# Decoder layer on eight cores: six staging buffers for the input weights, the first block's products row by row, sines ahead of the conversions

## The edit

- The input weights have six staging buffers instead of three; the three new ones lie in tiles that are written later. The first six rows are asked for without a wait.
- The norm's weight comes from the host as 128 x 8, instead of being rearranged by the transfer.
- The x blocks 0 and 1 are asked for after row 2, blocks 2 and 3 after row 5, and the second chunk of the turned x after three conversions of VectorE, not at the start.
- TensorE makes the first four products of block 0 row by row into four banks, each row as soon as it is converted; gate and latent query follow as before.
- ScalarE makes the first sines ahead of the conversions; the sums of squares of blocks 0 and 1 come between its second and third conversion, those of 2 and 3, the square root and those of 4 and 5 behind the conversions.

```diff
--- before.py
+++ after.py
@@ -77,7 +77,7 @@
     before = din("before", [128, 8])
     amask = din("amask", [128, 8 * 128])
     rope_inv = din("rope_inv", [128, 80])
-    pre_mix_norm = din("pre_mix_norm", [D])
+    pre_mix_norm = din("pre_mix_norm", [128, 8])
     w_in = din("w_in", [D, INC])
     ret_gn_w = din("ret_gn_w", [512])
     mla_q_norm = din("mla_q_norm", [384])
@@ -193,7 +193,8 @@
     krst = A.bf(4 * 96)
     cqn = A.bf(384)
     ckv_f32 = ckvnT.bitcast(F32)
-    stg0 = [ckv_f32[:, i * INC:(i + 1) * INC] for i in range(3)]
+    NST0 = 6
+    stg0 = [ckv_f32[:, i * INC:(i + 1) * INC] for i in range(3)] + [t.bitcast(F32)[:, 0:INC] for t in (cqnT, KT_A, retT)]
     w_in_src = w_in.rearrange("(k p) n -> p k n", p=128)
     dk4 = dk.rearrange("p (a s h) -> p a s h", a=2, s=4)
     gg3 = gg.rearrange("p (a h) -> p a h", a=2)
@@ -206,7 +207,7 @@
     NB = NBLK
 
     d_misc, d_pos = sem("d_misc"), sem("d_pos")
-    d_w0 = [sem("d_w0_%d" % i) for i in range(3)]
+    d_w0 = [sem("d_w0_%d" % i) for i in range(NST0)]
     d_xT = [sem("d_xT%d" % i) for i in range(2)]
     d_x = [sem("d_x%d" % i) for i in range(2)]
     g_const, a_const, v_const, a_w, v_w, v_pos = sem("g_const"), sem("a_const"), sem("v_const"), sem("a_w"), sem("v_w"), sem("v_pos")
@@ -231,18 +232,21 @@
 
     def sp_stage1(e):
         e.dma_start(out=inv80, in_=rope_inv).then_inc(d_misc, 16)
-        e.dma_start(out=pmn, in_=pre_mix_norm.rearrange("(k p) -> p k", p=128), allow_slow_non_contiguous=True).then_inc(d_misc, 16)
+        e.dma_start(out=pmn, in_=pre_mix_norm).then_inc(d_misc, 16)
         e.dma_start(out=che, in_=chunk_end).then_inc(d_misc, 16)
         e.dma_start(out=bef, in_=before).then_inc(d_misc, 16)
         e.dma_start(out=pos_i, in_=pos_all).then_inc(d_pos, 16)
         for k in range(8):
-            if k >= 3:
-                j = k - 3
+            if k >= NST0:
+                j = k - NST0
                 e.wait_ge(a_w if j % 2 == 0 else v_w, j // 2 + 1)
-            e.dma_start(out=stg0[k % 3], in_=w_in_src[:, k, :]).then_inc(d_w0[k % 3], 16)
-            if k < 2:
-                e.dma_start(out=XS[k], in_=x_all[k * 128:(k + 1) * 128, :]).then_inc(d_x[k], 16)
-        for n in range(2, NB):
+            e.dma_start(out=stg0[k % NST0], in_=w_in_src[:, k, :]).then_inc(d_w0[k % NST0], 16)
+            if k in (2, 5):
+                for n in (0, 1) if k == 2 else (2, 3):
+                    if n >= 2:
+                        e.wait_ge(a_sx, n - 1)
+                    e.dma_start(out=XS[n % 2], in_=x_all[n * 128:(n + 1) * 128, :]).then_inc(d_x[n % 2], 16)
+        for n in range(4, NB):
             e.wait_ge(a_sx, n - 1)
             e.dma_start(out=XS[n % 2], in_=x_all[n * 128:(n + 1) * 128, :]).then_inc(d_x[n % 2], 16)
 
@@ -381,11 +385,22 @@
                 ins = e.transpose(out=t6[:, h * 128:(h + 1) * 128], in_=ro[:, h * 128:(h + 1) * 128], identity=ident)
             ins.then_inc(p_tro, 1)
 
-        e.wait_ge(a_w, 4)
-        e.wait_ge(v_w, 4)
+
+        e.wait_ge(d_xT[0], 16)
+        for kc in range(8):
+            e.wait_ge(a_w if kc % 2 == 0 else v_w, kc // 2 + 1)
+            for b, (c0, ncols) in enumerate(((512, 512), (1024, 512), (2432, 288), (0, 512))):
+                ins = e.matmul(banks[b][:, 0:ncols], lhsT=XT[0][:, kc, 0:128], rhs=w_in3[:, kc, c0:c0 + ncols], start=(kc == 0), stop=(kc == 7))
+                if kc == 7:
+                    ins.then_inc((p_rk, p_rv, p_ck, p_rq)[b], 1)
+        e.wait_ge(v_rk, 1)
+        proj(0, 1536, 512, banks[0]).then_inc(p_rg, 1)
+        e.wait_ge(v_ve, 1)
+        proj(0, 2048, 384, banks[1]).then_inc(p_cq, 1)
         for n in range(NB):
             c, s = n // 4, n % 4
-            project(n)
+            if n >= 1:
+                project(n)
             if n >= 1:
                 update(n - 1)
             if s == 0 and c >= 1:
@@ -432,15 +447,18 @@
             e.wait_ge(v_st, c + 1)
             e.activation(out=xsd[:, 4 * c:4 * c + 4], in_=xv[:, 4 * c:4 * c + 4], func=AF.Sqrt).then_inc(a_sd, 1)
 
-        for n in range(2):
+        tables(0)
+        for k in range(0, 8, 2):
+            if k == 4:
+                squares(0)
+                squares(1)
+            e.wait_ge(d_w0[k % NST0], 16 * (k // NST0 + 1))
+            e.activation(out=w_in3[:, k, :], in_=stg0[k % NST0], func=AF.Copy, scale=pmn[:, k:k + 1]).then_inc(a_w, 1)
+        for n in range(2, 4):
             squares(n)
-        for k in range(0, 8, 2):
-            e.wait_ge(d_w0[k % 3], 16 * (k // 3 + 1))
-            e.activation(out=w_in3[:, k, :], in_=stg0[k % 3], func=AF.Copy, scale=pmn[:, k:k + 1]).then_inc(a_w, 1)
-        for n in range(2, 6):
+        deviation(0)
+        for n in range(4, 6):
             squares(n)
-        tables(0)
-        deviation(0)
         for n in range(NB):
             c, s = n // 4, n % 4
             if s == 2 and c >= 1:
@@ -566,8 +584,8 @@
             e.tensor_tensor(out=Rst, in0=Tt, in1=banks[4], op=ALU.add).then_inc(v_R, 1)
 
         for k in range(1, 8, 2):
-            e.wait_ge(d_w0[k % 3], 16 * (k // 3 + 1))
-            e.tensor_scalar(out=w_in3[:, k, :], in0=stg0[k % 3], scalar1=pmn[:, k:k + 1], scalar2=None, op0=ALU.mult).then_inc(v_w, 1)
+            e.wait_ge(d_w0[k % NST0], 16 * (k // NST0 + 1))
+            e.tensor_scalar(out=w_in3[:, k, :], in0=stg0[k % NST0], scalar1=pmn[:, k:k + 1], scalar2=None, op0=ALU.mult).then_inc(v_w, 1)
         row_stats(0)
         row_scale(0)
         for n in range(NB):
@@ -635,8 +653,7 @@
 
     def pool_stage1(e):
         cg.e = e
-        for c in range(2):
-            e.dma_start(out=XT[c], in_=x_turned[c]).then_inc(d_xT[c], 16)
+        e.dma_start(out=XT[0], in_=x_turned[0]).then_inc(d_xT[0], 16)
         cg.mark(e.memset(ones_t, 1.0))
         cg.mark(e.memset(epsc, EPS))
         for h in range(4):
@@ -706,6 +723,8 @@
             e.tensor_tensor(out=ro, in0=yn, in1=SGT[c % 2], op=ALU.mult).then_inc(g_ro, 1)
 
         turns(0)
+        e.wait_ge(v_w, 3)
+        e.dma_start(out=XT[1], in_=x_turned[1]).then_inc(d_xT[1], 16)
         turns(1)
         for n in range(NB):
             c, s = n // 4, n % 4
@@ -1568,6 +1587,7 @@
     wnames = ["pre_mix_norm", "w_in", "ret_gn_w", "mla_q_norm", "w_uq", "mla_kv_norm", "w_ukv", "w_o", "post_mix_norm",
               "pre_ffn_norm", "w_gate", "w_up", "w_down", "post_ffn_norm", "w_ple_proj", "ple_norm", "w_ple_gate", "b_ple_gate"]
     W = {n: np.ascontiguousarray(np.asarray(inputs[n], dtype=np.float32)[0]) for n in wnames}
+    W["pre_mix_norm"] = np.ascontiguousarray(W["pre_mix_norm"].reshape(8, 128).T)
     if "nc" not in _NC_CACHE:
         _NC_CACHE["nc"] = build_program()
     nc = _NC_CACHE["nc"]
```

## The computation

```python
def token_mixer(xn, positions, w_in, ...):
    proj = xn @ w_in                      # 2720 columns
    rq, rk, rv, rg, cq, ckv, kr = split(proj, 512, 512, 512, 512, 384, 256, 32)
    rq = rope(rq.reshape(shp), positions)
    rk = rope(rk.reshape(shp), positions) * (RET_HEAD_DIM ** -0.5)
    ry = retention_chunkwise(rq, rk, rv.reshape(shp))
    ret_out = jax.nn.silu(rg) * head_groupnorm(ry, ret_gn_w)
    ...                                   # latent attention from cq, ckv, kr
    return jnp.concatenate([ret_out, mla_out], axis=-1) @ w_o

xn = rmsnorm(h, pre_mix_norm)
h = h + rmsnorm(token_mixer(xn, ...), post_mix_norm)
...                                       # SwiGLU and the per-layer input embedding
```

## Baseline

| what | value |
|---|---|
| time, median of 3 runs | 1866.86 us (1863.76 to 1985.44) |
| profiled execution | 1865.08 us |
| its span, slowest core (cores 1854.0 to 1863.1) | 1863.1 us |
| TensorE matmul busy | 1610.6 us (86%) |
| ScalarE busy | 985.6 us (53%) |
| VectorE busy | 762.0 us (41%) |
| input weights, 8 transfers of 1360.0 KB, issue to landing | 14.6 us (median) |
| turned x, 16 transfers of 1024.0 KB | 8.9 us (median) |

### One profiled run, no edit

How to read it: one execution, slowest core, us unless ns; L and a number is a source line. 1 busy time by engine, 2 the same in 40 slices (tenths; PEclk the granted TensorE clock), 3 DMA queues, 4 the chain that set the end, 5 groups by cost and what they waited for, 6 DMA issues and landing times. The chain is left out here.

```text
span 1863.1 us, 39002 instructions; the slowest of 8 cores (1854.0 to 1863.1 us)
## 1 busy us (share of the span) xinstructions
PE 1610.6 (86%) x13984; PEld 980.6 (53%) x13984; DVE 762.0 (41%) x1684; ACT 985.6 (53%) x1474; POOL 465.3 (25%) x521
## 2 busy tenths in 40 slices
PE   0599999999948998899899888775999999999998
PEld 0255555555536787777777666332444444444443
DVE  0377677776756253044045010475122222121233
ACT  2545545556425988988989989442122121121243
POOL 2366666566450000000000310333011020010134
PEclk9999999999977999999999999888999999999999
DMA  8544435444151000000000745567622030130662
GB/s 207 192 105 112 114 103 126 103 114 114 47 72 17 2 2 2 2 2 2 2 3 2 124 70 88 177 223 172 117 69 96 1 129 35 38 126 1 181 226 113
DMA packets 55176, 159.81 MB, mean 86 GB/s; under 512 B 15408, under 2 KB 17456, under 8 KB 51760
## 3 DMA queue, kind: packets, MB, share of 16 engines
q1 hardware_dynamic: 35440, 116.11, 19.2%
q0 software_dynamic: 19552, 41.23, 13.6%
HBM read 162.37 MB, written 33.55 MB: 105 GB/s over the span
## 5 line engine op out<-in xcount | busy, mean ns | idle before, releaser
L1000 ACT ACTIVATE arena<-ps 128x1024 bf16<-128x1024 f32 x576 | 533.4, 975 | 62.5 <-PE ps L960 32.8
L256 PE MATMUL ps<-arena 128*128 128x512 bf16 (+2 forms) x1920 | 377.1, 352 | 85.1 <-DVE arena L570 64.8
L960 PE MATMUL ps<-arena 128*128 128x256 bf16 (+1 forms) x2304 | 353.6, 266 | 61.6 <-ACT arena L1000 49.1
L256 PEld LDWEIGHTS ps<-arena 128*128 128x128 bf16 x1920 | 183.0, 98 | 263.5 <-issue 101.5
L960 PEld LDWEIGHTS ps<-arena 128*128 128x128 bf16 x2304 | 197.8, 97 | 132.0 <-issue 104.0
L975 PE MATMUL ps<-arena 128*128 128x65 bf16 x4352 | 224.8, 193 | 3.4 <-issue 2.9
L975 PEld LDWEIGHTS ps<-arena 128*128 128x128 bf16 x4352 | 202.8, 97 | 13.0 <-issue 1.4
L1408 ACT ACTIVATE arena<-ps 128x512 f32<-128x512 f32 x88 | 52.7, 599 | 240.3 <-PE ps L1337 240.3
L1335 PE MATMUL ps<-arena 128*128 128x512 bf16 x704 | 169.2, 381 | 2.4 <-DVE arena L1478 1.7
L1337 PE MATMUL ps<-arena 128*128 128x512 bf16 x704 | 167.5, 378 | 0.0
L1357 PE MATMUL ps<-arena 128*128 128x512 bf16 x704 | 154.5, 378 | 5.4 <-DVE arena L1458 5.4
(11 more groups left out here) (204 smaller groups left out, 2134.0 us busy)
## 6 DMA issues: line engine op xcount, KB each, us to landing
arena<-x_all SPq DMA_DIRECT2D x80, 512.0 KB, 3.6
arena<-x_turned POOLq DMA_DIRECT2D x16, 1024.0 KB, 8.9
hs<-arena SPq DMA_DIRECT2D x28, 512.0 KB, 3.6
arena<-hs SPq DMA_DIRECT2D x28, 512.0 KB, 5.8
arena<-w_in SPq DMA_DIRECT2D x8, 1360.0 KB, 14.6
out<-arena SPq DMA_DIRECT2D x16, 512.0 KB, 2.7
end<-arena SPq DMA_DIRECT2D x12, 512.0 KB, 3.6
arena<-end SPq DMA_DIRECT2D x12, 512.0 KB, 14.2
```

Source lines behind the costliest of these rows:

```text
L256: ins = e.matmul(bank[:, 0:ncols], lhsT=xt[:, kc, t], rhs=w_in3[:, kc, c0:c0 + ncols], start=(kc == 0), stop=(kc == 7))
L960: ins = e.matmul(ps[:, c0:c0 + n], lhsT=KTS[h % 3][:, blk * 128:(blk + 1) * 128], rhs=QT3[:, h % 2, q], start=True, stop=(kc < 2 * g))
L1000: e.activation(out=PTS[t % 3][:, 0:n], in_=pairs[t % 2][:, 0:n], func=AF.Exp).then_inc(a_exp, 1)
```

## On the chip

Change in run time: -0.6%.

The changed kernel took 1855.08 us (median; before 1866.86 us), a ratio of 0.994 with a 95% interval of 0.9923 to 0.9958: 11.8 us by the medians, 8 to 14 us by the interval. The medians in us are over all runs; the ratios leave out executions in which a die ran at a lower clock, so that a ratio can differ a little from that of two medians. Cores of the profiled execution now span 1843.3 to 1853.2 us.

A forecast was written before the change was run, and what follows sets the result against it. Transfers were taken to bound the first 85 us, then waits behind the last weight row. 6 to 11 us plus 7 us made 13 to 18, likeliest 16: 1866.9 - 16, near 1850 us, range 1841 to 1859.

The forecast's parts named there:

- The last row sooner: Start of the kernel, before stage 1's regular pace: the last weight row lands 6 to 11 us earlier, near 52 to 57 us.
- The price of the first turned block: Transfers at the start: one turned-input block was counted at 6.7 us of the transfer engines' time.
- The gap closed: Transfers from 32 to 40 us: with three staging buffers the engines are busy 0.40 and 0.30, about 5 us lost.
- Less behind the last row: Behind the last conversion: the sixth product starts some 6 us after it instead of 14.5 us; 7 us more gained.
- Its cause: Behind the last row: only a quarter row's worth of products remains (1.7 us) and the sines are there.
- Carried to the end: From 85 us on: TensorE is over 90% busy in stage 1, on the path, so the 16 us gain stays.

## Review

### Why the prediction was right, and where its terms were not

The forecast was 1850 us (1841 to 1859), a gain of 16 us made of two terms: the last weight row 6 to 11 us sooner, and 7 us less behind it. The time of 1855.08 us lies in the range, and the gain of 11.8 us has the forecast's sign; it is less than the 13 to 18 us of the forecast's own sum. The split between the terms was wrong: the first was nearly absent, the second larger than forecast, and a range wider than the sum took up the rest. That the time came out in it is in part luck.

The main cause, outright: the wait between the last weight row and the regular pace of stage 1 became shorter by about 9 us, because no sums of squares and no sines stand between that row and the rotation any more, and only the last row's four of the first 32 products do; the row itself came only 1.5 us sooner. Two marks are used below: the last conversion, with which VectorE turns the last weight row into bf16, and the first state product, TensorE's first product for the retention state, at which the regular pace begins. Over eight cores the first state product came at 75.49 us instead of 85.95 us; the last conversion started at 59.90 us instead of 61.41 us.

- **The last row sooner: mis-sized.** 6 to 11 us were forecast, 1.5 us measured. The sum held the transfer engines' work (13.2 MB of weights and x rows, one turned block, which is a chunk of the turned x) and allowed the second turned block no more than 5 us. It took nearly the whole of its price: asked for once VectorE had made its third conversion, the sixth row's, it held the engines for 30.8% of the 20 us from 40 us on, 6.2 us, and the last row waited. Asked for after the last conversion instead, it let that conversion start at 54.50 us, 5.40 us sooner, in the middle of what was forecast, and the kernel took 0.9916 of the time before, against 0.994. That arrangement would have made the predicted time (1851.5 us measured, 1850 forecast). The price of the first turned block was too low as well: 6.7 us were counted, and in the changed kernel it held the engines for 8.0 us (40.0% of the first 20 us).
- **Two queues share the engines.** The second turned block is on another queue than the weights, was asked for later than all of them, and still took its share before they were done. The Trainium skill ("DMA: Bandwidth & Descriptors", section "Queues, rings and completion order") says that each transfer engine goes round the queues that have work for it. The trace agrees in that both queues were served side by side, with 67.6% and 30.8% of the engines' time from 40 to 60 us; in what order their packets went it does not show.
- **The gap closed: right, spent elsewhere.** Transfer engines that were busy 0.40 and 0.30 from 32 to 40 us are busy 1.00 and 0.99. With three buffers put back, the last conversion starts 3.15 us later and the ratio is 0.9958; its interval overlaps the changed kernel's. What was won pays for x blocks 2 and 3, 1.05 MB, by an estimate about 3 us at the 326 to 358 GB/s that the engines delivered from 32 to 48 us, which now come ahead of the last row. With these two blocks put back behind the weights, the last conversion starts at 51.99 us, 7.9 us sooner, as over half of the turned block's time then falls behind it too; and the time (0.9945) is still the changed kernel's, as the blocks' sums of squares are then what comes last.
- **Less behind the last row: right, and larger.** This term was put at 7 us, from a gate's product (there counted as the sixth) some 6 us behind the last conversion, where it was 14.5 us before. It is 5.8 us on the slowest core, and to the first state product about 9 us are saved.
- **Its cause: only half of it named.** The forecast laid it to the products made row by row and to the early sines. With both undone, and only the loads' part left (six buffers, the order of the transfers, the norm's weight laid out by the host), the kernel took 0.9969 of the time before and the first state product came at 79.39 us: 6.56 of the 10.46 us come with the loads alone. In the kernel before, four sums of squares, three of them after a wait for their x block, stand between the last row and the sines; the timeline of that kernel shows the last two of them, the sines and the square root that the rotation waits for:

```profile
69.32 1.06 ACT L419 ACTIVATE arena<-arena 128x1024 f32<-128x1024 f32 x1 [2.77 <-DMA arena<-x_all]
...
70.84 1.06 ACT L419 ACTIVATE arena<-arena 128x1024 f32<-128x1024 f32 x1 [0.37 <-DMA arena<-x_all]
...
73.30 0.47 ACT L428 ACTIVATE arena<-arena 128x320 f32<-128x320 f32 x1
...
75.44 0.21 ACT L433 ACTIVATE arena<-arena 128x4 f32<-128x4 f32 x1
```

  With the loads' part alone two of the four are done by then, and ScalarE makes the first sines 5.0 us behind the last conversion's start instead of 10.4 us (73.30 - 62.88).
- **Products row by row and early sines: 3.9 us, but only together.** With the loads' part in place, the first state product comes at 79.39 us with neither, at 79.67 us with the row products alone, at 79.20 us with the early sines alone, and at 75.49 us with both. Each takes away one of two waits of the same length. With the sines late, GpSimd's second set of angles, which begins only behind them, and the rotation that waits for it hold the chain up to 75 us; with the products in whole groups, TensorE itself is busy without a break for 15.89 us behind the last conversion.
- **Carried to the end: right.** 10.46 us at the first state product, 10.5 us at the first product of the attention stage (551.20 to 540.68 us), 11.8 us in the time. Stage 1, in which TensorE is busy for over 90% of most slices, gives nothing back here; with the turned block asked for last, 1.3 of the 5.44 us did go.

What stays open: how much of the loads' 6.56 us is the x order and how much the buffers was not parted in that arrangement, only on top of the whole change. The row products and early sines were not tried with the old loads, so 6.56 and 3.9 us are what each part brings in this order and not shares that hold in any other. The small transfer of the norm's weight was not tried by itself.

### What to carry to other kernels

Where a start is bound by transfers, add up everything that the engines must move before the last piece that is needed, on all queues, and ask of each transfer whether it could come after that piece; more buffers win only until the engines are busy throughout. A transfer that is put last may hold up the next piece, so look at every core: with the turned block last, one of the eight waited 7.7 us for the x block beside it. If two chains of equal length run to the same point, shortening one of them shows nothing, so an edit that measures zero may still be half of a gain.

### What the runs showed of the hardware

The turned block is f32 in memory and bf16 on the chip. The profile counts 1.05 MB for it, the bytes written; by the second block's engine time of 6.2 us that is 169 GB/s, half of what the plain loads reach (326 to 358 GB/s). By the 2.1 MB read it is 338 GB/s, like them. The first block took 8.0 us. So a stretch with 209 GB/s can have engines that are busy all the time, as from 52 to 56 us.

TensorE's granted clock fell, although the kernel got faster: the mean over the profiled execution is 0.966 to 0.970, before 0.973 to 0.976. In the slowest core's rows it is 1.00 up to 36 us and from 40 us on 0.50 (1.2 of 2.4 GHz), while the engine makes four products now and then; it rises again among the products from the gate's on:

```profile
40.00:44.00 4.00, 1.68 (x4) 0.44 (x4) 1.18 (x1) 0.98 (x1) 0.00 (x0) 0.50 1.00 337
...
68.00:70.00 2.00, 2.00 (x6) 0.68 (x5) 1.90 (x5) 0.00 (x0) 0.00 (x0) 0.50 0.96 367
70.00:72.00 2.00, 2.00 (x10) 0.98 (x9) 0.00 (x0) 0.00 (x0) 1.26 (x1) 0.71 0.25 74
72.00:74.00 2.00, 2.00 (x11) 0.89 (x10) 0.73 (x3) 1.80 (x4) 0.00 (x0) 1.00 0.01 4
```

It cost little: the 40 products from the gate's on took 9.89 us, before 9.45 us. The clock that the profile shows is not yet the pace: in the kernel before, at a shown clock of 1.00, the first products took about 0.4 us each (8 in 3.23 us), about as long as the four of a row at 0.50 (1.68 us in all):

```profile
64.00:68.00 4.00, 3.23 (x8) 1.17 (x9) 1.23 (x6) 2.30 (x4) 0.00 (x0) 1.00 0.42 121
```
